# Moving the last row-summed block's ones products of two FFNs from in front of the output part to behind it

**Profile.** The page is one execution under the profiler, slowest core; times in us unless marked ns, Lnnn a source line. Parts: engine busy times, 40 slices in busy tenths (PEclk is TensorE's granted clock), DMA queues, the critical chain, the costliest instruction groups (busy, mean ns, idle before and its releaser), DMA issues.

```text
span 3617.0 us, 58089 instructions
## 1 busy us (share of the span) xinstructions
PE 3435.8 (95%) x25326; PEld 2896.4 (80%) x25326; DVE 2141.4 (59%) x3251; ACT 1406.1 (39%) x2249; POOL 170.5 (5%) x306
## 2 busy tenths in 40 slices
PE   6999999899899999999978999989999999999898
PEld 4887886699688788778757998768887888779897
DVE  3775345788567625576476544553558854565674
ACT  3222334566332223223345443443243333344553
POOL 0110000000001000110100000010001100020000
PEclk8999999899899999999988999999999999999999
DMA  6664221000246523665534542222235643334453
GB/s 217 216 195 151 67 88 47 2 4 4 82 157 204 186 94 123 227 199 164 108 134 131 180 145 82 65 65 70 93 103 186 196 144 106 105 94 140 158 180 105
DMA packets 271855, 453.67 MB, mean 125 GB/s; under 512 B 15761, under 2 KB 159249, under 8 KB 269425
## 3 DMA queue, kind: packets, MB, share of 16 engines
q1 hardware_dynamic: 237840, 332.62, 28.6%
q0 software_dynamic: 33760, 117.34, 10.6%
HBM read 447.24 MB, written 1.94 MB: 124 GB/s over the span
## 4 chain that ended last, share of the span: by engine, by line
PE 82%; DVE 9%; ACT 4%; DMA 3%; issue 1%; SPq 0%; DVEq 0%; ACTq 0%
PE bank L1211 80%; DVE W L2101 2%; DVE WR L2092 2%; ACT W L1722 2%; DMA ring<-in_w_ada 1%; ACT WR L1722 1%; PE bank L1456 1%; DMA ring<-in_w_mod 1%; DVE W L2092 1%; DVE HL L2092 1%; DMA ring<-in_ffn_out 1%; DVE small L2411 0%; ACT H L1722 0%; DVE X L2101 0%; DVE H L2092 0%
## 5 line engine op out<-in xcount | busy, mean ns | idle before, releaser
L1211 PE MATMUL bank<-HH,WR 128*128 128x512 f32 (+1 forms) x9312 | 2431.7, 348 | 63.3 <-DVE WR L2092 40.8
L1211 PEld LDWEIGHTS bank<-HH,WR 128*128 128x128 f32 x9312 | 1644.2, 192 | 304.9 <-DVE WR L2092 46.3
L1211 PE MATMUL bank<-HL,WR 128*128 128x512 f32 (+1 forms) x4656 | 1602.4, 344 | 0.0
L1211 PEld LDWEIGHTS bank<-HL,WR 128*128 128x128 f32 x4656 | 896.3, 193 | 97.3
L2092 DVE TENSOR_TENSOR WR<-ring,WR 128x2048 fp32r<-128x2048 f32 (+3 forms) x300 | 673.2, 2249 | 493.0 <-ACT WR L1722 492.4
L1722 ACT ACTIVATE WR<-ring 128x2048 fp32r<-128x2048 f32 (+3 forms) x300 | 561.4, 1879 | 706.1 <-PE bank L1211 617.7
L1722 ACT ACTIVATE W<-bank 128x512 f32<-128x512 f32 (+4 forms) x583 | 271.3, 473 | 698.6 <-PE bank L1211 662.4
L2101 DVE SCALAR_TENSOR_TENSOR W<-ring,vec,W 128x1024 f32<-128x1024 f32 x308 | 382.0, 1280 | 95.4 <-DMA ring<-in_w_mod 69.9
L1211 PE MATMUL bank<-W 64*64 64x64 f32 (+4 forms) x4000 | 268.2, 264 | 28.5 <-ACT W L1722 28.1
L1211 PEld LDWEIGHTS bank<-W 64*64 64x64 f32 (+3 forms) x4000 | 192.2, 144 | 89.3 <-ACT W L1722 49.8
L2101 DVE SCALAR_TENSOR_TENSOR W<-bank,vec,W 128x510 f32<-128x510 f32 (+1 forms) x206 | 130.6, 634 | 112.3 <-ACT W L1722 108.5
(11 more groups left out here) (114 smaller groups left out, 2291.8 us busy)
## 6 DMA issues: line engine op xcount, KB each, us to landing
ring<-in_ffn_in SPq DMA_DIRECT2D x176, 512.0 KB, 5.0
ring<-in_w_mod POOLq DMA_DIRECT2D x128, 512.0 KB, 4.5
ring<-in_w_in SPq DMA_DIRECT2D x52, 1024.0 KB, 5.1
ring<-in_ffn_out SPq DMA_DIRECT2D x176, 256.0 KB, 3.8
ring<-in_w_up SPq DMA_DIRECT2D x88, 512.0 KB, 5.0
ring<-in_w_ada POOLq DMA_DIRECT2D x80, 512.0 KB, 4.5
ring<-in_w_down SPq DMA_DIRECT2D x88, 256.0 KB, 3.4
ring<-in_w_mod SPq DMA_DIRECT2D x8, 1024.0 KB, 8.3
```

The costliest lines, as they stand in the source:

```text
L1211: return e.matmul(o, l, r, start=start, stop=stop, skip_group_check=True)
```

**Starting point.**

- median of three runs: 3622.16 us
- the profiled execution, its time and its span: 3618.95 us, 3617.0 us
- TensorE matmuls, weight loads: 3435.8 us (95%), 2896.4 us (80%)
- VectorE, ScalarE, GpSimd: 2141.4 us (59%), 1406.1 us (39%), 170.5 us (5%)
- TensorE's share of the chain that ended last: 82%
- TensorE's idle time put down to VectorE's writes of W by line 2101: 16.6 us in 3 waits, longest 7.0 us
- mean granted TensorE clock: 0.973 of full speed

**Computes.**

```python
m_lat = (silu_c @ w_mod[l] + b_mod[l]).reshape(Bsz, N_MOD, 1, D)     # nine blocks of 1024 per layer
m_ctx = (silu_cc @ w_mod[l] + b_mod[l]).reshape(N_MOD, D)
x   = x   + 0.5 * m_lat[:, 2] * swiglu(modulate(rms_norm(x),   m_lat[:, 0], m_lat[:, 1]), ffn_in[l, 0], ffn_out[l, 0])
ctx = ctx + 0.5 * m_ctx[2]    * swiglu(modulate(rms_norm(ctx), m_ctx[0],    m_ctx[1]),    ffn_in[l, 0], ffn_out[l, 0])
def swiglu(h, w_in, w_out):
    gate, up = jnp.split(h @ w_in, 2, axis=-1)
    return (jax.nn.silu(gate) * up) @ w_out
```

**Change tried.** In `ffn`, the pending steps are emitted in front of the output part only where the output part has row sums of its own (`deep`). Three FFNs are given `rows`: `f00` and `2` without `deep`, `f10` with it. For the first two, the steps `rows_sum` and `rows_tr` of the last block stay in PENDING and are taken by `first_group` of the next projection (`eq` of the even mixer behind `f00`, the input part of `f10` behind `2`). The convolution FFN has a function of its own, which is unchanged.

```diff
             if rows:
                 for _ in rows[0]:
                     pass
-                now(PENDING)
+                if deep:
+                    now(PENDING)
             if rows and not deep:
                 rows_end()
             lin_deep(name + "o", w_out, G, ntok, mod, i0 + 2, after, name + "i", each=background(*deep) if deep else None)
```

**Forecast.** TensorE, busy in 95% of the span, was taken to bound the kernel. Each FFN saves 8.0 + 0.6 - 1.9 = 6.7 us and two save 13.4 us, giving 3608.8 us, between 3603.5 and 3614.5.

**After the run.** The kernel needs nearly the same time, 0.29% less.

The changed kernel took 3610.32 us (median of nine runs, 3603.67 to 3617.10) against 3620.41 us for the kernel before in nine runs. The ratio is 0.9971, with a 95% interval of 0.9960 to 0.9982: about 10.5 us less (6.5 to 14.5). The profiled execution has a span of 3607.3 us against 3617.0.

A forecast was written before the change was run, and what follows sets the result against it.

The forecast's parts named there:

- the clock: Behind each FFN turn's remaining idle gap, a short slow stretch worth 1.7 us against 2.3 us lost now: 0.6 us saved.
- Which wait ended last: At each FFN's turn, the output part needs only its first two parts and should start 8.0 us sooner.
- The idle gap that remains: TensorE still idles some 3.3 us between an FFN's last input matmul and its output part.
- What the products cost in their new place: Ones and column products return inside the nearly gapless next first group; charged at 1.9 us per FFN.
- the chain laid bare again in the next first group: Slower case: 4.4 us from ones products to output part exposed again behind the FFN, 3631 us; chance 0.04.
- the 1.7: Loss in us expected per FFN from the slow stretch behind the remaining idle gap, against 2.3 us before.
- The sum: Each of two FFNs saves 6.7 us, together 13.4 us, giving 3608.8 us; faster by over 0.2% with chance 0.82.

**Why the prediction was right, but for the clock.**

**Which wait ended last: right.** The prediction said that TensorE stood idle in front of the output part for the last row sum of the FFN (VectorE's last slice, ones products, ScalarE's copy, column products), while the output part itself needed only two low parts that VectorE writes earlier. This is the main cause of the measured gain. In the changed kernel the output part starts 3.8 and 3.6 us after the start of the last input matmul instead of 11.7 and 11.6: 7.9 and 8.0 us sooner, where 8.0 was forecast. The idle gap that remains is 3.4 and 3.2 us, where some 3.3 was forecast. It is the chain as a whole that cost. Of the first FFN's 7.9 us, 3.6 are the shorter wait on VectorE (6.96 against 3.39 us) and 4.4 are the products with their copy. With only the column products moved, the output part started 2.3 and 2.1 us sooner; with the products left in place and VectorE's last two slices cut short, 4.0 and 5.0 us sooner.

**What the products cost in their new place: right in kind, a little too dear.** They were charged at 1.9 us in the next first group, the first column group of the projection behind the FFN. They cost 1.35 and 1.33 us: in the first of these groups the ones products added 0.86 us (1.50 us with the norm's eight against 0.64 for those alone), the column products 0.5. With the products left out, that group fell back to its old length, 18.61 us. ScalarE and VectorE, which wait for them in order, held TensorE up no further there, so the way in which the change could have lost, the chain laid bare again in the next first group, did not come about.

**The clock: wrong, and with the wrong sign.** The forecast was that the stretch at half clock behind the gap would cost 1.7 us instead of 2.3, a saving of 0.6 us per FFN. The output part instead took 0.7 and 1.0 us longer than before. The measure is the changed kernel with the gap filled by four constant matmuls: there the clock stayed at full, and the output part took 116.6 us in both FFNs. Against that, the kernel before lost 2.2 and 1.6 us in its output parts, and the changed kernel 2.9 and 2.7. So the 1.7 is the term that failed. It is half of 3.4 us. The stretch that followed a gap of 2.46 us elsewhere in the trace was about that long (clock 0.96, 0.50 and 0.69 in three windows of 2 us from 1604); the one behind the first turn's gap lasted 6.8 us, twice as long. In the kernel before it lasted some 13.6 us (3.8 us within 309 to 316, all of 316 to 324, 1.8 us within 324 to 326):

```profile
309.00:316.00 7.00, 0.81 (x4) 0.34 (x2) 7.00 (x9) 1.15 (x2) 0.00 (x0) 0.73 0.00 0
316.00:318.00 2.00, 1.24 (x8) 0.20 (x8) 0.71 (x1) 0.00 (x0) 0.00 (x0) 0.50 0.10 12
...
324.00:326.00 2.00, 2.00 (x7) 1.57 (x6) 1.32 (x2) 1.80 (x3) 0.00 (x0) 0.54 1.05 396
```

But before, most of it lay over idle time and small products, and 4.7 us over the output part's matmuls; now 6.2 of the 6.8 us do. The error was to size the new stretch after a short one elsewhere, instead of asking which work it would fall on. The Trainium skill puts the penalty of a throttled stretch at its length times one minus the clock's share ("TensorE: Matmul & The Clock Gate", section "Terms"). The trace agrees where the stretch is counted over matmuls alone: half of 6.2 us is 3.1, beside 2.9 measured. Counted whole it does not: half of the 13.6 us before is 6.8, while the output part lost 2.2 us and the small products 1.8 (1.93 against 1.07 us and 1.87 against 0.95).

**The sum: right, in part because errors cancelled.** Forecast were 13.4 us for both FFNs and 3608.8 us. The two turns with what follows them gained 5.9 + 5.6 = 11.5 us in the trace, and the runs 10.5 us (6.5 to 14.5). The clock took 1.3 and 1.6 us per FFN away from the forecast, the cheaper products gave 0.6 back to each. The time came nearer to the forecast than the saving did, because the forecast started from 3622.16 us, the median of three runs; from the 3620.41 of nine the same saving makes 3607.0. That the profiled spans differ by 9.7 us only is mainly a stretch in the third FFN that waits for loads: it took 4.7 us longer in the changed kernel's profile. In six profiles it took 126.4 to 132.3 us; 127.1 is from a kernel with the whole change and the gap filled, and the three longest are from kernels with the change or part of it, so whether the change has a share in it stays open.

**What to carry to other kernels.**

Work whose result is needed much later should not be put into the bottleneck engine's queue at a point where its inputs come last. There it costs the wait for them and every step of the chain behind it; where the inputs have long been ready, the same matmuls cost their own time (1.3 us here, against 8 us for wait, copy and products in front of the output part). When a wait on TensorE is shortened but not closed, look at which matmuls the half-clock stretch will land on. Filling the gaps of 3.4 and 3.2 us that remain with matmuls whose result nobody reads was worth another 5.1 us over both FFNs in the trace here, nearly half of the change's 11.5.

**What the runs showed of the hardware.**

The same idle time did not always meet the same clock. In the kernel before with VectorE's last two slices cut short, TensorE idled 2.90 us at both turns. At the first the eight ones matmuls behind the gap then took 1.94 us, at half clock (0.50 from 312 on); at the second they took 1.07 us, at full clock (1.00 from 1244 to 1246), and the fall came only behind them (0.92 from 1246 to 1247, then 0.50; the column products took 1.60 us there, against 0.95 at full clock). From the last input matmul to the first norm sums behind the output part the first FFN took 126.87 us and the second 125.83, so the place of the fall was worth about 1 us here, and one trace of a gap of this length isn't a rule.
